# A modulation vector formed inside the MLP blocks: from TensorE products to VectorE row sums

## The chip, the core and the metric

The kernel runs on one core of a Trainium2 chip. The metric is the device time of one execution in microseconds (us); the time of a version is the median of its runs. Engines are named as in the profile: PE (TensorE matmul) and PEld (its weight loads), DVE (VectorE), ACT (ScalarE), POOL (GpSimd), SP (SyncE, which here only issues DMAs).

## The reference, cut to what matters

Two transformer blocks run one after the other on 1024 tokens of width 1024. The first has a convolution, a retention and a cross attention, and then an MLP of width 4096; the second is modulated by a vector, and has windowed attention and 16 experts. What the change touches is that vector and, around it, the retention and the MLP of the first block:

```
mod   = silu(c)     @ w_ada + b_ada     # 1024 by 6144, used as six rows of 1024
mod_c = silu(c_ctx) @ w_ada + b_ada     # only its first two rows are used later
h = h + square(relu(rmsnorm(h, g) @ up_w)) @ down_w   # first block's MLP
...
second block: modulate(rmsnorm(x, g_mix), shift = mod[0], scale = mod[1]), ...
```

All is float32. Products of activations and weights are taken as three products of float32r halves: `hi*hi + hi*lo + lo*hi`, where ACT makes the `hi` of a weight by a copy and DVE the `lo` by a subtraction.

## The kernel before

The program is written by hand as one instruction stream for each engine, with semaphores between them; each engine works its own stream strictly in order. No scheduler moves anything.

**The retention stage** (lines 1603 to 1649 on PE, 825 to 841 on ACT, 1184 to 1245 on DVE) goes through eight chunks of 128 tokens. A chunk is a chain over three engines: PE transposes (L1613), ACT copies the keys (L828), DVE splits the query heads (`ret_a`, L1196 to L1199), PE forms the scores (L1621), DVE masks them (L1204), PE forms the output (L1627, L1635, L1639), DVE and ACT normalise it (`ret_b`, L1212 to L1231), PE transposes it back (L1648), ACT and DVE split it (L841, L1235). DVE has other work in the first five chunks: two convolution taps a chunk (`conv_tap`, L1154, four instructions each), one behind the masking and one behind `ret_b`.

The modulation vector is formed between these steps on PE: `ada_step` (L1588 to L1601) is called three times a chunk, once ahead of the scores and twice behind the output. Each of the 24 steps takes 1 MB of `w_ada` that SP has loaded into `w_raw` (L610), multiplies it by the two silu columns (four products of 512 columns, L1600), and every other step begins with the bias as a product of one row (L1597). ACT copies the twelve results out (L839), POOL stores them to `mod_rows` in DRAM (L702) and loads the bias pieces (L704). Behind the retention come two means over the convolution's channels (L1655, L1661), each 8 and 8 products.

**The MLP** goes through eight blocks of 512 hidden columns; blocks 1 to 6 are a hardware loop on every engine. In a block PE makes eight tiles of hidden rows (the up phase, `gemm_features`) and 16 tiles of output (the down phase, tiles q = 0 to 15, 12 products of 512 columns each), in four PSUM banks that go round. DVE adds each output tile to the residual (L1318), which frees its bank. At the end of a block ACT must split the next block's up weights (`split_hi`, L373, four quarters) and DVE subtract (`split_lo`, L380) before PE can begin. The first quarter may begin when the last tile no longer reads the first quarter of `w_hi`:

```
elif j < 3:  nc.scalar.wait_ge(w_used, off * 3 + 3 * (b - 1) + j + 1)   # set inside tile q = 15
else:        nc.scalar.wait_ge(acc_ready, off * 12 + LAST[b - 1] + 1)   # last quarter: tile finished
```

Before block 7 DVE forms the modulated gain (L1326) from `mod_rows`, which POOL loads as rows at the start of the MLP.

Of the kernel before, what the change touches and what calls it, by code (L numbers as in the profile page):

```python
# [56 lines left out]
CC2 = CM + 2 * P  # L57
CPERS = CC2 + 2 * NT * 32
RM = 0
# [8 lines left out]
def shape_constants():  # L68
# [12 lines left out]
    for n, f in enumerate((np.cos, np.sin)):  # L81
        t = f(ang).reshape(NT, P, 32).transpose(1, 0, 2).reshape(P, NT * 32)
        c[:, CC2 + n * NT * 32:CC2 + (n + 1) * NT * 32] = t
    r = np.zeros((P, RPERS), np.float64)
    g = 1.0 - 2.0 ** (-5.0 - np.arange(HR))
# [14 lines left out]
def build(nc, x, mem, positions, norm_mix_w, w_in, conv_w, conv_b, conv_ln_w, conv_ln_b, ret_gn_w, w_out,  # L100
# [67 lines left out]
    VEC = at("vector_rows", [37, 512], F32, O_T + 1088)  # L168
    BIAS = at("mod_bias", [1, 2, 512], F32, O_T + 1088)
    C8 = at("c_rows", [16, P], F32, O_T + 32 * 2 + 512)  # L170
# [5 lines left out]
    YST = at("ret_stats", [P, 4, 8], F32, o); o += 128  # L176
    MODB = at("mod_out", [2, 2, 512], F32, o); o += 4096
    assert o <= O_AH + 16 * K
# [26 lines left out]
    UL = at("hidden_lo", [P, 4, S], F32R, O_R + 16 * K)  # L205
    UF = at("hidden_f32", [P, 2, 512], F32, O_T)
    GF = at("gain_row_final", [P, D], F32, O_T + 4 * K)
    JUNK = at("squares_row", [P, D], F32, O_T)
# [57 lines left out]
    with ExitStack() as stack:  # L266
        def sem(name):
            return stack.enter_context(nc.semaphore(name))
# [264 lines left out]
        def residual_pe(b, n0, ni):  # L533
# [7 lines left out]

        ADA_STEPS = 2 * (6 * D // 512)
        ada_in = [sem("ada_in0"), sem("ada_in1")]
        bias_in, mod_made, mod_out = [sem("bias_in0"), sem("bias_in1")], sem("mod_made"), [sem("mod_out0"), sem("mod_out1")]
        ada_acc = sem("ada_acc")
        c_tp, c_silu = sem("c_transposed"), sem("c_silu")
# [3 lines left out]
        conv_n = sem("conv_ops")  # L550
        sg_ready, u_ready = sem("sigmoid_ready"), sem("conv_u_ready")
# [3 lines left out]
        ret_d, ret_sq, ret_sd, ret_yn, ret_ty, ret_hi, ret_lo, ret_gw = (  # L555
            sem(s) for s in ("ret_d", "ret_sq", "ret_sd", "ret_yn", "ret_ty", "ret_hi", "ret_lo", "ret_gw"))
        ln_mean, ln_d, ln_sq, ln_var, ln_sd, ln_yn, ln_silu, ln_hi, ln_lo = (
# [31 lines left out]
        def _(sp):  # L589
# [13 lines left out]

            for n in range(ADA_STEPS):
                block_, half = n // 2, n % 2
                if n < 2:
                    sp.wait_ge(w_ready, 4 * (B_WO - 1) + 2 * (half + 1))
                else:
                    sp.wait_ge(ada_acc, n - 1)
                sp.dma_start(raw[:, half, :, :], w_ada_2[0, 512 * half:512 * (half + 1), 512 * block_:512 * (block_ + 1)]  # L610
                             .rearrange("(k p) n -> p k n", p=P)).then_inc(ada_in[half], 16)
            sp.wait_ge(ada_acc, ADA_STEPS)
            load_blocks(B_WO, B_ML)
# [61 lines left out]
        def _(pool):  # L675
# [11 lines left out]
            with nc.allow_non_contiguous_dma(reason="1024 positions"):  # L687
                pool.dma_start(POS[:, :], positions[0].rearrange("(t p) -> p t", p=P)).then_inc(vec_in, 16)
            row(SINK[:, :], sink_2[0], vec_in)
            pool.memset(EPSC[:, :], EPS).then_inc(pad_done, 1)  # L690

# [4 lines left out]
            row(GNW[:, :], ret_gn_w, ret_in)  # L696

            for j in range(ADA_STEPS // 2 + 2):
                if j >= 2:
                    i = j - 2  # L700
                    pool.wait_ge(mod_made, i + 1)
                    pool.dma_start(mod_d[:, 512 * i:512 * (i + 1)], MODB[:, i % 2, :]).then_inc(mod_out[i % 2], 16)  # L702
                if j < ADA_STEPS // 2:
                    pool.dma_start(BIAS[:, j % 2, :], b_ada_2[:, 512 * j:512 * (j + 1)]).then_inc(bias_in[j % 2], 16)  # L704
            for n in range(2):
                pool.wait_ge(mod_out[n], 16 * (ADA_STEPS // 4))

# [12 lines left out]
            row(GAIN[:, :], norm_mlp_w, gain_in)  # L720
            pool.wait_ge(nm_tp, 2 * N_B2)
            row(GAIN[:, :], g_mix_2[0], mod_in)
            row(XN[:, 0, :], mod_d[0, D:2 * D], mod_in)
# [67 lines left out]
        def _(act):  # L791
# [32 lines left out]
            for t in range(NT):  # L824
# [8 lines left out]

                for j in range(ADA_STEPS // 2):
                    if 3 * t < 2 * j + 2 <= 3 * t + 3:
                        act.wait_ge(ada_acc, 2 * j + 2)
                        if j >= 2:
                            act.wait_ge(mod_out[j % 2], 16 * (j // 2))
                        act.activation(MODB[:, j % 2, :], BK[2 + j % 2][0:2, :], ACT.Copy).then_inc(mod_made, 1)  # L839
                act.wait_ge(ret_ty, t + 1)  # L840
# [9 lines left out]
            for n in range(2):  # L850
                act.wait_ge(mod_out[n], 16 * (ADA_STEPS // 4))
            for c in range(4):
# [81 lines left out]

            with act.Fori(0, NFB - 1) as f:
                mlp_block(f)
                split_hi(B_ML + 2, off=2 * f)
            mlp_block(NFB - 1)

# [149 lines left out]
        def _(dve):  # L1089
# [213 lines left out]
            def mlp_block(f, after=None):  # L1303
                for m in range(8):
# [7 lines left out]
                for q in range(16):  # L1312
                    if q == 15:
                        split_lo(B_ML + 2, off=2 * f)
                    n = T_ML + 8 + q
                    dve.wait_ge(acc_ready, f * 24 + n + 1)
                    xs = X[:, q // 2, 512 * (q % 2):512 * (q % 2 + 1)]
                    dve.tensor_tensor(xs, xs, acc(n), ALU.add).then_inc(acc_dve, 1)  # L1318
                    if after is not None and q % 2 == 1:
                        after(q // 2)  # L1320

            def two_norms(t):

                if 1 <= t <= NT:
                    plain_rows(t - 1, X[:, t - 1, :])
# [5 lines left out]
            dve.sem_inc(u_lo, 2)  # L1331
            with dve.Fori(0, NFB - 1) as f:
                mlp_block(f)

            dve.wait_ge(mod_in, 64)
            dve.scalar_tensor_tensor(out=GAIN[:, :], in0=XN[:, 0, :], scalar=1.0, in1=GAIN[:, :], op0=ALU.add,
                                     op1=ALU.mult).then_inc(gain_made, 1)
            dve.wait_ge(gain_made, 1)
            mlp_block(NFB - 1, after=two_norms)
# [231 lines left out]
        def _(pe):  # L1571
# [17 lines left out]

            def ada_step(n):  # L1590
                j, half = n // 2, n % 2
                if half == 0:
                    if j >= 2:
                        pe.wait_ge(mod_made, j - 1)
                    pe.wait_ge(bias_in[j % 2], 16 * (j // 2 + 1))

                    pe.matmul(BK[2 + j % 2][0:2, :], RC[0:1, RB:RB + 2], BIAS[:, j % 2, :], start=True, stop=False)  # L1597
                pe.wait_ge(ada_in[half], 16 * (j + 1))
                for k in range(4):
                    m = pe.matmul(BK[2 + j % 2][0:2, :], CS[:, :, 4 * half + k], raw[:, half, k, :], start=False,  # L1600
                                  stop=(half == 1 and k == 3))  # L1601
                m.then_inc(ada_acc, 1)


            pe.wait_ge(ret_in, 32)
            for t in range(NT):
# [44 lines left out]
            pe.wait_ge(conv_n, 4 * TAPS)  # L1651
            pe.wait_ge(mod_made, ADA_STEPS // 2)
            for h in range(2):
# [83 lines left out]

            def mlp_block(f, after=None, first=False):
                if first:
# [3 lines left out]
                for q in range(16):  # L1743
# [19 lines left out]
            with pe.Fori(1, NFB - 1) as f:  # L1763
                mlp_block(f)
            mlp_block(NFB - 1, after=lambda t: norm_transpose(N_B2 + t - 3) if t >= 3 else None)
# [214 lines left out]
```

## Time and profile before

| | us |
|---|---|
| median of 3 runs (2886.95 to 2890.45) | 2889.46 |
| the profiled execution, its own time | 2888.26 |
| its span, first to last instruction | 2886.4 |
| retention, first to last chunk | 270.6 to 453.6 |
| one MLP block in the loop, e.g. | 978.5 to 1066.9 |

The profiled execution's time is 1.86 us more than its span, and 1.2 us less than the median. Time is read from the chain that ended last: where PE is on it, work on other engines costs nothing, and a gap of PE counts in full.

### The profile page before, as it was taken

The page shows a single profiled execution, that of the slowest core. Times are in us where ns is not written, and L with a number is a line of the kernel's source. Part 1 is how long each engine was busy: PE and PEld are TensorE (multiplying, and loading weights), DVE is VectorE, ACT ScalarE, POOL GpSimd, SP SyncE. Part 2 cuts the span into 40 slices and gives each one's busy share as a digit, 9 for nine tenths or more (in the row PEclk, how much of TensorE's full clock was granted, in tenths as well). Part 3 has the DMA queues.
Part 4 walks back from the last instruction along what each step waited for, and adds up shares of the span by engine and source line. Part 5 has one row for each costly group of instructions (what it writes and reads, how often), then busy time and mean ns, then how long its engine had stood idle before and what let it go on. Part 6 is the DMA issues. An engine that isn't in the chain of part 4 may idle for free.

```text
span 2886.4 us, 30174 instructions
## 1 busy us (share of the span) xinstructions
PE 2640.9 (91%) x12235; PEld 2056.0 (71%) x12235; DVE 1446.9 (50%) x1844; ACT 868.2 (30%) x1241; POOL 106.9 (4%) x154
## 2 busy tenths in 40 slices
PE   6999886999999999999999889999980999999994
PEld 5886333888888888888888678799870666667661
DVE  4299765332534233332335741566459755555552
ACT  4111113242523111221113321233152444444441
POOL 0000000000000000000000100000010000000001
PEclk9999898999999999999999999999985999999997
DMA  3101344013012110110111310100143799999985
GB/s 133 59 30 65 127 141 173 30 66 117 30 37 72 46 58 29 58 58 29 58 50 38 110 59 32 71 1 1 74 190 129 278 370 367 366 365 363 365 289 189
DMA packets 117788, 369.75 MB, mean 128 GB/s; under 512 B 6069, under 2 KB 7109, under 8 KB 117696
## 3 DMA queue, kind: packets, MB, share of 16 engines
q1 hardware_dynamic: 100688, 309.88, 29.0%
q0 software_dynamic: 17008, 58.58, 6.3%
q8 instruction: 67, 1.10, 0.2%
q14 instruction: 25, 0.20, 0.0%
HBM read 343.21 MB, written 25.21 MB: 128 GB/s over the span
## 4 chain that ended last, share of the span: by engine, by line
PE 84%; DVE 10%; ACT 3%; DMA 2%; issue 1%; POOL 0%; DVEq 0%; ACTq 0%; POOLq 0%
PE banks L386 21%; PE banks L387 20%; PE banks L388 20%; PE banks L1902 7%; DVE conv_out L1154 3%; PE banks L1845 2%; DVE w_lo L380 1%; PE banks L461 1%; PE banks L1600 1%; PE banks L1835 1%; PE banks L1821 1%; PE banks L1826 1%; PE banks L1726 1%; PE banks L1705 1%; ACT w_hi L373 1%
## 5 line engine op out<-in xcount | busy, mean ns | idle before, releaser
L1535 DVE TENSOR_TENSOR expert_w_lo<-expert_w,expert_w_hi 128x2048 fp32r<-128x2048 f32 x128 | 287.1, 2286 | 220.5 <-ACT expert_w_hi L1047 220.2
L386 PE MATMUL banks<-act_hi,w_hi 128*128 128x512 f32 x960 | 376.8, 393 | 10.0 <-DVE vectors_T L1100 7.3
L387 PE MATMUL banks<-act_lo,w_hi 128*128 128x512 f32 x960 | 375.2, 391 | 0.0
L388 PE MATMUL banks<-act_hi,w_lo 128*128 128x512 f32 x960 | 375.0, 391 | 0.0
L373 ACT ACTIVATE w_hi<-w_raw 128x1024 fp32r<-128x1024 f32 x152 | 156.8, 1057 | 583.1 <-PE banks L388 578.5
L386 PE MATMUL banks<-w_hi,act_hi 128*128 128x512 f32 (+1 forms) x704 | 274.5, 390 | 29.7 <-DVE act_lo L1263 17.1
L1047 ACT ACTIVATE expert_w_hi<-expert_w 128x2048 fp32r<-128x2048 f32 x128 | 237.5, 1905 | 175.8 <-DMA expert_w<-in_w_gate 77.0
L380 DVE TENSOR_TENSOR w_lo<-w_raw,w_hi 128x1024 fp32r<-128x1024 f32 x152 | 181.4, 1223 | 200.6 <-ACT w_hi L373 196.0
L387 PE MATMUL banks<-w_lo,act_hi 128*128 128x512 f32 (+1 forms) x704 | 270.8, 385 | 0.0
L388 PE MATMUL banks<-w_hi,act_lo 128*128 128x512 f32 (+1 forms) x704 | 270.7, 384 | 0.0
L1902 PE MATMUL banks<-expert_w,expert_hidden_T 128*128 128x512 f32 x512 | 222.7, 593 | 1.9 <-ACT expert_hidden_T L1076 1.1
L386 PEld LDWEIGHTS banks<-act_hi,w_hi 128*128 128x128 f32 x960 | 181.3, 189 | 50.5 <-issue 8.2
L388 PEld LDWEIGHTS banks<-act_hi,w_lo 128*128 128x128 f32 x960 | 181.2, 189 | 38.0
L387 PEld LDWEIGHTS banks<-act_lo,w_hi 128*128 128x128 f32 x960 | 181.2, 189 | 37.2
L386 PE MATMUL banks<-expert_w_hi,expert_rows_T_hi 128*128 128x512 f32 x512 | 202.8, 396 | 2.4 <-DVE expert_rows_T_lo L1539 2.4
L386 PE MATMUL banks<-w_hi,hidden_hi 128*128 128x512 f32 x512 | 200.6, 392 | 2.8 <-DVE w_lo L380 2.8
L387 PE MATMUL banks<-expert_w_lo,expert_rows_T_hi 128*128 128x512 f32 x512 | 200.9, 392 | 0.0
L388 PE MATMUL banks<-expert_w_hi,expert_rows_T_lo 128*128 128x512 f32 x512 | 200.9, 392 | 0.0
L388 PE MATMUL banks<-w_hi,hidden_lo 128*128 128x512 f32 x512 | 199.3, 389 | 0.0
L387 PE MATMUL banks<-w_lo,hidden_hi 128*128 128x512 f32 x512 | 199.3, 389 | 0.0
L1318 DVE TENSOR_TENSOR x_tokens<-x_tokens,banks 128x512 f32<-128x512 f32 x128 | 87.6, 686 | 201.4 <-PE banks L388 201.3
L1902 PEld LDWEIGHTS banks<-expert_w,expert_hidden_T 128*128 128x128 f32 x512 | 96.0, 190 | 117.4 <-issue 114.3
(313 smaller groups left out, 3787.8 us busy)
## 6 DMA issues: line engine op xcount, KB each, us to landing
expert_w<-in_w_gate SPq DMA_DIRECT2D x32, 2048.0 KB, 10.0
expert_w<-in_w_up SPq DMA_DIRECT2D x32, 2048.0 KB, 10.2
expert_w<-in_w_down SPq DMA_DIRECT2D x32, 2048.0 KB, 7.9
w_raw<-in_w_ada SPq DMA_DIRECT2D x24, 1024.0 KB, 5.1
w_raw<-in_w_in SPq DMA_DIRECT2D x18, 1024.0 KB, 5.3
w_raw<-in_mlp_up_w SPq DMA_DIRECT2D x16, 1024.0 KB, 5.5
w_raw<-in_mlp_down_w SPq DMA_DIRECT2D x16, 1024.0 KB, 5.0
w_raw<-in_w_out SPq DMA_DIRECT2D x8, 1024.0 KB, 5.3
```

What stands on the lines that cost most here:

```text
L373: nc.scalar.activation(WH[:, 2 * j:2 * j + 2, 0:width], raw[:, half, 2 * (j % 2):2 * (j % 2) + 2, 0:width], ACT.Copy).then_inc(w_hi, 1)
L380: nc.vector.tensor_tensor(WL[:, 2 * j:2 * j + 2, 0:width], raw[:, j // 2, 2 * (j % 2):2 * (j % 2) + 2, 0:width], WH[:, 2 * j:2 * j + 2, 0: ...
L386: nc.tensor.matmul(o_, lh, rh, start=start, stop=False)
L387: nc.tensor.matmul(o_, lh, rl, start=False, stop=False)
L388: return nc.tensor.matmul(o_, ll, rh, start=False, stop=stop)
L461: m = nc.tensor.transpose(BK[4 + q % banks][:, c * P:(c + 1) * P], XN[:, i % 2, k * P:(k + 1) * P], IDN)
L1047: act.activation(EWH[slot][:, 2 * j:2 * j + 2, :], EW[slot][:, 2 * j:2 * j + 2, :], ACT.Copy).then_inc(w_hi, 1)
L1154: i_ = dve.scalar_tensor_tensor(out=YC[:, c, :], in0=src, scalar=w, in1=YC[:, c, :], op0=ALU.mult, op1=ALU.add)
L1318: dve.tensor_tensor(xs, xs, acc(n), ALU.add).then_inc(acc_dve, 1)
L1535: dve.tensor_tensor(EWL[slot][:, c, :], EW[slot][:, c, :], EWH[slot][:, c, :], ALU.subtract).then_inc(w_ready, 1)
L1845: m = pe.matmul(BK[6 + t % 2][:, AD * h:AD * (h + 1)], PT2[y % 2][:, n * P:(n + 1) * P], V2[:, kt, 64 * (h // 4):64 * (h // 4) + 64], star ...
L1902: m = pe.matmul(PAIR[pair][:, 512 * half:512 * (half + 1)], lhs[:, k, :], EW[slot + k // 4][:, k % 4, 512 * half:512 * (half + 1)], start= ...
```

## The change

The 24 `ada_step`s leave the retention, with SP's 24 loads, ACT's 12 copies and POOL's 12 bias loads and 12 stores there. In their place, in MLP blocks 1 to 6:

- POOL loads `w_ada` in pieces of two row groups by 512 columns (512 KB), eight a block into two slots; a slot is loaded again when DVE has used it (`ada_free`).
- DVE multiplies a piece by the silu column of each row group and adds it to a 128 by 512 sum (`ada_piece`): in blocks 1 and 2 for both vectors, 32 instructions a block, in blocks 3 to 6 for one, 16. The pieces stand behind the residuals of tiles 0, 2, 4, 6, 7, 9, 11 and 13.
- PE adds the 128 partitions with a two-column selector (`mod_sum`), one float32 product of 512 columns for each vector, behind tile 10 and behind tile 15.
- ACT copies the result out (`mod_copy`), twice, behind the block's hidden tiles and ahead of the split of the next block's up weights.
- POOL stores it with an accumulating DMA on top of the bias, which it has written to `mod_rows` at the program's start. The rows are loaded, and the gain formed on DVE, within the last blocks instead of before.

```diff
 @@ SP
-            for n in range(ADA_STEPS):
...
-                sp.dma_start(raw[:, half, :, :], w_ada_2[0, 512 * half:512 * (half + 1), 512 * block_:512 * (block_ + 1)]
-                             .rearrange("(k p) n -> p k n", p=P)).then_inc(ada_in[half], 16)
 @@ POOL
+            def ada_loads(f, first=False):
+                for i in range(8):
+                    if not first:
+                        pool.wait_ge(ada_free, 8 * (f - 1) + (i - 1))
...
+                    pool.dma_start(ADR[:, i % 2, :, :], w_ada_2[0, P * k:P * (k + 2), bass.ds(1024 * (f - 1) + 512 * (i // 4), 512)]
...
+                    if i == 1 and not first:
+                        mod_store(f - 1, 1)
+                mod_store(f, 0)
 @@ ACT, retention
-                for j in range(ADA_STEPS // 2):
...
-                        act.activation(MODB[:, j % 2, :], BK[2 + j % 2][0:2, :], ACT.Copy).then_inc(mod_made, 1)
 @@ ACT, MLP
+            def mod_copy(f, i, first=False):
+                act.wait_ge(ada_acc, 2 * (f - 1) + (i + 1))
+                if not first:
+                    act.wait_ge(mod_out[i], 16 * (f - 1))
+                act.activation(MODB[:, i, :], BK[6 + i][0:2, :], ACT.Copy).then_inc(mod_made, 1)
+            def with_ada(f, first=False):
                 mlp_block(f)
+                for i in range(2):
+                    mod_copy(f, i, first)
                 split_hi(B_ML + 2, off=2 * f)
 @@ DVE
+            ADA_AT = [0, 2, 4, 6, 7, 9, 11, 13]
+            def ada_piece(f, i, both, first=False):
...
+                dve.wait_ge(ada_in[i % 2], 64 * (f - 1) + 16 * (i // 2 + 1))
...
+                for k in (kk, kk + 1):
+                    for v in vs:
+                        w, sums = ADR[:, i % 2, k % 2, :], ADS[:, blk, v, :]
+                        if k == 0:
+                            ins = dve.tensor_scalar(sums, w, CS[:, v, k:k + 1], None, ALU.mult)
+                        else:
+                            dve.wait_ge(ada_n, done + (len(vs) * (k - 1) + v + 1))
+                            ins = dve.scalar_tensor_tensor(out=sums, in0=w, scalar=CS[:, v, k:k + 1], in1=sums,
+                                                           op0=ALU.mult, op1=ALU.add)
+                        ins.then_inc(ada_n, 1)
 @@ PE, retention
-                ada_step(3 * t)
...
-                ada_step(3 * t + 1)
-                ada_step(3 * t + 2)
 @@ PE, MLP
+            def mod_sum(f, i, both, first=False):
...
+                for v in range(2 if both else 1):
+                    m = pe.matmul(BK[6 + i][0:2, :], CST[:, CSEL + v:CSEL + v + 2], ADS[:, i, v, :], start=(v == 0),
+                                  stop=(v == 1 or not both))
+                m.then_inc(ada_acc, 1)
...
+                    if both is not None and q in (10, 15):
+                        mod_sum(f, int(q == 15), both, ada_first)
```

How the instructions stand, engine by engine. PE in the second chunk of the retention, before (`w_raw` holds `w_ada`, `silu_c` the two columns):

```order
L1613 MATMUL banks<-consts_sb,ret_qk 128x128 x4
L1600 MATMUL banks<-w_raw,silu_c 2x512 x4
L1621 MATMUL banks<-ret_q_heads,ret_k_T 128x512 x2
L1627 MATMUL banks<-ret_v,ret_k_decayed 128x256 x2
L1635 MATMUL banks<-ret_state,ret_q_decayed 128x256 x2
L1639 MATMUL banks<-ret_v,ret_scores 128x64 x8
L1597 MATMUL banks<-mod_bias,ret_consts 2x512
L1600 MATMUL banks<-w_raw,silu_c 2x512 x8
L1648 MATMUL banks<-consts_sb,ret_y 128x128 x4
```

and the same chunk now:

```order
L1649 MATMUL banks<-consts_sb,ret_qk 128x128 x4
L1656 MATMUL banks<-ret_q_heads,ret_k_T 128x512 x2
L1662 MATMUL banks<-ret_v,ret_k_decayed 128x256 x2
L1670 MATMUL banks<-ret_state,ret_q_decayed 128x256 x2
L1674 MATMUL banks<-ret_v,ret_scores 128x64 x8
L1681 MATMUL banks<-consts_sb,ret_y 128x128 x4
```

The rows on `silu_c` and `mod_bias` are gone, and nothing of PE stands between the retention's own steps.

ACT at the end of an MLP block in the loop, before (the last hidden tile, then the split of the next block's up weights):

```order
L922 ACTIVATE hidden_hi<-hidden_f_113 128x512 x2
L367 REGISTER_ALU
L369 REGISTER_ALU
L373 ACTIVATE w_hi<-w_raw 128x1024
L369 REGISTER_ALU
L373 ACTIVATE w_hi<-w_raw 128x1024
```

and now:

```order
L929 ACTIVATE hidden_hi<-hidden_f_111 128x512 x2
L944 ISA
L946 REGISTER_ALU
L947 ACTIVATE mod_out<-banks 2x512
L944 REGISTER_ALU
L947 ACTIVATE mod_out<-banks 2x512
L370 REGISTER_ALU
L372 REGISTER_ALU
L376 ACTIVATE w_hi<-w_raw 128x1024
```

Two copies of `mod_out` now stand ahead of the first quarter of `w_hi`; the second waits for the sum behind tile 15.

PE at the end of a block of the loop that sums one vector, now (`ada_sums` are DVE's sums, `consts_sb` holds the selector); before, the products of the next block follow the last `hidden_lo` row directly:

```order
L389 MATMUL banks<-w_hi,hidden_hi 128x512
L390 MATMUL banks<-w_lo,hidden_hi 128x512
L391 MATMUL banks<-w_hi,hidden_lo 128x512
L1775 REGISTER_ALU
L1779 MATMUL banks<-ada_sums,consts_sb 2x512
L1813 REGISTER_ALU
L1813 COMPARE_AND_BRANCH
L389 MATMUL banks<-act_hi,w_hi 128x512
```

One product has come in between the last tile of a block and the first of the next.

## Rows read from the trace of the kernel before

**Rows 1.** The page: span, and the chain that ended last, by engine

```profile
span 2886.4 us, 30174 instructions
...
PE 84%; DVE 10%; ACT 3%; DMA 2%; issue 1%; POOL 0%; DVEq 0%; ACTq 0%; POOLq 0%
```

**Rows 2.** Stretches: length, busy us (instructions) per engine, granted clock, DMA share, GB/s

```profile
348.00:370.60 22.60, 17.09 (x59) 6.54 (x57) 19.25 (x28) 2.86 (x6) 1.98 (x4) 0.94 0.44 140
...
978.00:1066.00 88.00, 87.28 (x384) 71.76 (x384) 30.32 (x41) 16.71 (x25) 0.00 (x0) 1.00 0.14 48
```

**Rows 3.** Waits within the retention: waiter, releaser, total us, times, longest

```profile
DVE ret_scores L1204 <- PE banks L1621: 34.5, 8, 6.7
```

**Rows 4.** Timeline of DVE, chunks 1, 2 and 5: start, length, [idle before <- releaser]

```profile
302.26 1.29 DVE L1204 TENSOR_TENSOR ret_scores<-banks,ret_consts 128x512 f32<-128x512 f32 x2 [2.08 <-PE banks L1621]
303.47 4.87 DVE L1154 SCALAR_TENSOR_TENSOR conv_out<-conv_in,vectors_T,conv_out 128x1024 f32<-128x1024 f32 x4
...
329.44 1.29 DVE L1204 TENSOR_TENSOR ret_scores<-banks,ret_consts 128x512 f32<-128x512 f32 x2 [6.68 <-PE banks L1621]
...
402.42 1.29 DVE L1204 TENSOR_TENSOR ret_scores<-banks,ret_consts 128x512 f32<-128x512 f32 x2 [3.65 <-PE banks L1621]
```

**Rows 5.** Timeline of PE in the retention and the means behind it

```profile
293.00 1.11 PE L1648 MATMUL banks<-consts_sb,ret_y 128*128 128x128 f32 x4 [2.45 <-DVE ret_y L1231]
...
342.75 0.65 PE L1648 MATMUL banks<-consts_sb,ret_y 128*128 128x128 f32 x4 [1.89 <-DVE ret_y L1231]
...
349.99 1.98 PE L1621 MATMUL banks<-ret_q_heads,ret_k_T 128*128 128x512 f32 x4 [0.93 <-DVE ret_k_decayed L1199]
...
398.83 3.56 PE L1621 MATMUL banks<-ret_q_heads,ret_k_T 128*128 128x512 f32 x4 [2.63 <-DVE ret_k_decayed L1199]
402.22 1.03 PE L1627 MATMUL banks<-ret_v,ret_k_decayed 128*128 128x256 f32 x4
...
403.95 1.89 PE L1639 MATMUL banks<-ret_v,ret_scores 128*128 128x64 f32 x16
...
406.72 7.03 PE L1600 MATMUL banks<-w_raw,silu_c 128*2 128x512 f32 x16
...
452.46 7.10 PE L1655 MATMUL banks<-conv_out,consts_sb 128*128 128x512 f32 x16 [0.18 <-ACT mod_out L839]
466.16 9.16 PE L1661 MATMUL banks<-conv_squares,consts_sb 128*128 128x512 f32 x16 [6.59 <-ACT conv_squares L846]
```

**Rows 6.** Timeline of ACT: a copy of the vector behind the products above

```profile
413.78 0.59 ACT L839 ACTIVATE mod_out<-banks 2x512 f32<-2x512 f32 x1 [2.57 <-PE banks L1600]
```

**Rows 7.** Timeline of PE, ACT and DVE from one MLP block to the next

```profile
1064.55 3.90 ACT L373 ACTIVATE w_hi<-w_raw 128x1024 fp32r<-128x1024 f32 x4 [38.56 <-PE banks L388]
...
1065.64 4.63 DVE L380 TENSOR_TENSOR w_lo<-w_raw,w_hi 128x1024 fp32r<-128x1024 f32 x4 [1.08 <-ACT w_hi L373]
...
1066.16 0.39 PE L388 MATMUL banks<-w_hi,hidden_lo 128*128 128x512 f32 x1
...
1066.92 0.50 PE L386 MATMUL banks<-act_hi,w_hi 128*128 128x512 f32 x1 [0.37 <-DVE w_lo L380]
```

**Rows 8.** Timeline of PE where the MLP ends and the second block begins

```profile
1604.52 0.77 PE L386 MATMUL banks<-w_hi,act_hi 128*128 128x512 f32 x1 [3.03 <-DVE w_lo L380]
```

**Rows 9.** The chain behind it, in order of time: start, length, engine and line

```profile
1605.28 0.43 PE banks L387
...
1610.40 0.26 PE banks L387
1610.67 0.23 PE banks L388
```

**Rows 10.** Timeline of DVE: a residual in the down phase, a 512-column step in the retention

```profile
1050.27 0.69 DVE L1318 TENSOR_TENSOR x_tokens<-x_tokens,banks 128x512 f32<-128x512 f32 x1 [2.03 <-PE banks L388]
...
411.01 0.69 DVE L1229 TENSOR_TENSOR ret_y<-ret_y,ret_stats 128x512 f32<-128x512 f32 x1
```

**Rows 11.** DMA issues of POOL: size, median us from issue to landing

```profile
x_tokens<-in_x POOLq DMA_DIRECT2D x8, 512.0 KB, 7.4
...
x_between_blocks<-x_tokens POOLq DMA_DIRECT2D x8, 512.0 KB, 11.6
```

More of the change, by code:

```diff
@@ L57 @@
 CC2 = CM + 2 * P
-CPERS = CC2 + 2 * NT * 32
+CSEL = CC2 + 2 * NT * 32
+CPERS = CSEL + 8
 RM = 0
@@ L689, in _ @@
             row(SINK[:, :], sink_2[0], vec_in)
+            for v in range(2):
+                pool.dma_start(mod_d[v:v + 1, :], b_ada_2).then_inc(bias_in, 16)
             pool.memset(EPSC[:, :], EPS).then_inc(pad_done, 1)
@@ L933, in mlp_block @@
                 hidden_hi(7, f)
-            with act.Fori(0, NFB - 1) as f:
+            def mod_copy(f, i, first=False):
[4 more added lines that the diff above has]
+            def with_ada(f, first=False):
                 mlp_block(f)
+                for i in range(2):
+                    mod_copy(f, i, first)
                 split_hi(B_ML + 2, off=2 * f)
+            mlp_block(0)
+            split_hi(B_ML + 2)
+            with_ada(1, first=True)
+            with act.Fori(2, NFB - 1) as f:
+                with_ada(f)
             mlp_block(NFB - 1)
@@ L1301, in hidden_lo, with mlp_block @@
                                   ALU.subtract).then_inc(u_lo, 1)
-            def mlp_block(f, after=None):
+            def ada_piece(f, i, both, first=False):
+                blk, kk = i // 4, 2 * (i % 4)
+                vs = range(2) if both else range(1)
+                done = (f - 1) * 32 + 16 * blk if both else (f - 1 - ADA_BOTH) * 16 + (32 * ADA_BOTH + 8 * blk)
+                dve.wait_ge(ada_in[i % 2], 64 * (f - 1) + 16 * (i // 2 + 1))
+                if i % 4 == 0 and not first:
+                    dve.wait_ge(ada_acc, 2 * (f - 1) + (blk - 1))
+                for k in (kk, kk + 1):
[8 more added lines that the diff above has]
+                        ins.then_inc(ada_n, 1)
+                dve.wait_ge(ada_n, done + len(vs) * (kk + 2))
+                dve.sem_inc(ada_free, 1)
+            def mlp_block(f, after=None, both=None, first=False):
                 for m in range(8):
@@ L1320, in mlp_block @@
                         after(q // 2)
+                    if both is not None and q in ADA_AT:
+                        ada_piece(f, ADA_AT.index(q), both, first)
             def two_norms(t):
+                if t == 0:
+                    dve.wait_ge(mod_in, 64)
+                    dve.scalar_tensor_tensor(out=GAIN[:, :], in0=XN[:, 0, :], scalar=1.0, in1=GAIN[:, :], op0=ALU.add,
+                                             op1=ALU.mult).then_inc(gain_made, 1)
+                    dve.wait_ge(gain_made, 1)
                 if 1 <= t <= NT:
@@ L1331, in _ @@
             dve.sem_inc(u_lo, 2)
[L1332 to L1338, printed above, removed]
+            mlp_block(0)
+            mlp_block(1, both=True, first=True)
+            with dve.Fori(2, 1 + ADA_BOTH) as f:
+                mlp_block(f, both=True)
+            with dve.Fori(1 + ADA_BOTH, NFB - 1) as f:
+                mlp_block(f, both=False)
             mlp_block(NFB - 1, after=two_norms)
@@ L1588, in _ @@
             gemm_tokens(4, T_G)
[L1590 to L1602, printed above, removed]
             pe.wait_ge(ret_in, 32)
@@ L1736, in first_hidden, with mlp_block @@
                     pe.wait_ge(nm_lo, 2 * (N_MLP + 8))
-            def mlp_block(f, after=None, first=False):
+            def mod_sum(f, i, both, first=False):
+                if both:
+                    pe.wait_ge(ada_n, 32 * (f - 1) + 16 * (i + 1))
+                else:
+                    pe.wait_ge(ada_n, 16 * (f - 1 - ADA_BOTH) + (32 * ADA_BOTH + 8 * (i + 1)))
+                if not first:
+                    pe.wait_ge(mod_made, 2 * (f - 1) + (i - 1))
+                for v in range(2 if both else 1):
+                    m = pe.matmul(BK[6 + i][0:2, :], CST[:, CSEL + v:CSEL + v + 2], ADS[:, i, v, :], start=(v == 0),
+                                  stop=(v == 1 or not both))
+                m.then_inc(ada_acc, 1)
+            def mlp_block(f, after=None, first=False, both=None, ada_first=False):
                 if first:
```

63 lines of the change are left out of this document (31 added, 32 removed).

## The prediction

> **What bounds the kernel now.** I read the chain that ended last first: PE holds 84% of it and DVE 10% [rows 1]. The change touches two stages, and they have different limits, so I read the busy time by stretch next [rows 2]. In a retention chunk with convolution taps DVE is busy 19.25 of 22.6 us, and PE waits for it; in an MLP block PE is busy 87.3 of 88.0 us at the full clock and DVE 30.3. So work leaves a stage where PE has room and enters one where PE has none. What remains is to see what the retention gives back, and what the MLP pays, at each place where an engine waits.
>
> **The retention: what goes.** All that PE's `ada_step`s can cost here passes through one wait: DVE waits for the scores (L1204 on L1621), 34.5 us over eight chunks [rows 3]. Where no step is in the way the wait is 2.08 us (chunk 1: the score product itself), where a step is queued ahead of it 6.68 (chunk 2) [rows 4]. Eight waits of 2.08 are 16.6, so at best 34.5 - 16.6 = 17.9 us go. The steps behind the output are hidden by the taps and `ret_b` in any case; that is why 24 steps of some 3.4 us (16 records in 7.03 us [rows 5]) are worth so little here.
>
> **The retention: what comes back.** The 2.08 holds only at the full clock. The score product takes 1.98 us after a short gap of PE, and 3.56 after a gap of 2.63 us, the records twice as far apart: the lower of the two levels, 1.2 instead of 2.4 GHz [rows 5]; DVE's wait is then 3.65 [rows 4]. Without the steps PE has nothing to do while DVE runs a tap (4.87 us [rows 4]) or `ret_b`, which is longer than that gap, ahead of every score product. I therefore take 3.65 in all eight chunks: 29.2 us, and the saving shrinks to 34.5 - 29.2 = 5.3. In chunks 0 to 4 the output products behind the scores lie beside a tap and cost nothing; at the low level throughout they would take twice the 3.5 us from 402.22 to the end of L1639 [rows 5], 7.0, against mask and tap of 1.29 + 4.87 [rows 4], so about 1 us a chunk at most. In chunks 5 to 7 there is no tap: these products cost from 0 (in chunk 5 the level was back at 402.22, when the scores ended) to 3.5 more. I take 1.0 a chunk, near that row, 3.0 in all. The transposes back (L1648) go from 0.65 to 1.11 [rows 5], 0.46 in three chunks, 1.4. The first mean behind the retention (L1655, 7.10 at full level) can come to what L1661 takes after a gap, 9.16 [rows 5]; half of that time is hidden behind DVE's subtractions, and I take 1.0 of 0 to 2.1. Sum: -5.3 + 3.0 + 1.4 + 1.0 = +0.1. The ends are -17.9 (clock always full) and -5.3 + 5.0 + 10.5 + 1.4 + 2.1 = +13.7 (low level wherever it can be).
>
> The Trainium skill, page "TensorE: Matmul & The Clock Gate", section "HAM oscillation — how this bites in real kernels", has a loop that idles between bursts pay the lower clock at the start of every burst. The trace bears this out for single gaps [rows 5]; taken for each of the six block ends below as well, with the full price of [rows 8, 9], it would add 7.2 to my sum, some 2936 in all.
>
> SP's 24 loads, ACT's 12 copies and POOL's 24 transfers also leave, and the weights behind the retention are loaded early. None of these ends a wait on the path that isn't ended by DVE or PE anyway; I cost this at nothing.
>
> **The MLP: products on PE.** A float32 product of 512 columns with two stationary columns comes as two records; 16 records end 7.03 us after the first starts, the last being 0.59 long, so 0.86 us a product [rows 5]. Blocks 1 and 2 have four such products, blocks 3 to 6 two: 16 products, 13.8 us, all on PE's path, with no gap to take them.
>
> **The MLP: the end of a block.** This is the larger term. Now ACT starts the next block's first quarter of `w_hi` at 1064.55, inside tile 15; DVE follows at 1065.64, PE's next product starts at 1066.92, and PE's last one is issued until 1066.16 + 0.23 = 1066.39 [rows 7], so PE loses 0.5. From start of the split to PE it is 2.37 us. After the change ACT works in order, and the second `mod_copy` stands ahead of that split. It waits for the sum behind tile 15. For one vector: the product ends 0.86 + 0.16 us after 1066.39 (its last record outlasts its spacing by 0.16), at 1067.41; ACT starts 0.03 us later, as 413.75 to 413.78 does [rows 5, 6], copies for 0.59, and splits from 1068.03; PE resumes at 1070.40 instead of 1066.92: +3.48. For two vectors +4.34. In them one and two of the 0.86s above are contained. With the product behind tile 10 a block costs 4.34 (one vector) or 6.06 (two): 4 x 4.34 + 2 x 6.06 = 29.5 us.
>
> **The MLP: the clock after the gap.** PE then stands still for 1070.40 - 1067.25 = 3.15 us. The nearest row is the end of the MLP, where PE waits 3.03 us for the same two splits [rows 8]: 13 products follow 0.43 apart until 1610.40, and then 0.23 [rows 9]; 5.9 us instead of 3.0, so 2.9 lost. The gap of 2.63 cost 1.6 (3.56 against 1.98), and one of 1.89 nothing [rows 5]. Six block ends at 0 to 2.9 are 0 to 17.4. I take 1.7 each, 10.2: the mean of the two that fell, 2.25, for three ends in four.
>
> **The MLP: DVE, POOL and DMA.** A 512-column step takes 0.69 us, with what lies between two of them at most 0.75 [rows 10]. A piece is four steps in blocks 1 and 2, some 3 us, or two. DVE idles 2.03 of each 2.72 us between residuals [rows 10], pieces come two tiles apart with one exception, and four PSUM banks let a residual be late by about two tiles. So the sums themselves are hidden. Piece i's load starts when piece i - 2 is used, 8 to 11 us ahead of its place; a 512 KB load by POOL landed in 7.4 us, at worst 11.6 [rows 11]. At 7.4 it is in time. Behind a late load stand DVE's residuals, and PE behind them; this is a rival. The gain formed in block 7 is one more DVE step at tile 1, where DVE has room; its rows land with 40 us to spare.
>
> **Sum.** 2888.3 (the profiled execution) + 0.1 + 29.5 + 10.2 = 2928.1; the median stands 1.2 higher: 2929.
>
> **Rivals.**
> *The clock stays up.* If short bursts suffice to hold the full level, the retention gives 17.9 and the block ends cost only the stop: 2889.5 - 17.9 + 29.5 = 2901. Against it: a level fell in the rows after each gap over 2.4 us that I looked at, in the retention and behind the MLP [rows 5, 8]. With the full level in the retention alone it would be 2911.
> *PE does not stop at block ends* (the other side: not slower). Place: the six block ends. Price: only PE's added products, 13.8, if the split of the next weights were not held up by the copy; with the clock up, 2889.5 - 17.9 + 13.8 = 2885, no change by measure. It decides where ACT reaches the first quarter of `w_hi` before PE has finished tile 15, as now (1064.55 against 1066.39 [rows 7]). Against it: the order on ACT puts two copies ahead of the split. For it only that 84 us of PE records (12 times 7.03) leave the retention.
> *The loads are late.* At 11.6 us [rows 11] a slot takes 11.6 + 3 in a cycle of some 11 us, so the sixth piece behind the two loaded ahead is about 3 x 3.6 = 11 us late, less the 5 us that the sum behind tile 15 can wait: 4 to 6 us a block, some 25 in all: 2954. The Trainium skill, page "SBUF — State Buffer", section "🔬 SBUF: two separate sides", says that DMAs issued by POOL starve while DVE runs an instruction in a mode that takes both ports. By it, only the first step of each sum would hold a load up, by under a microsecond, since the others read two tensors. No run here shows it for such loads.
>
> **How the numbers follow.** Chances: my forecast 0.72 (2912 to 2946), clock up in part or wholly 0.12 (2901 to 2912), loads late 0.11 (2946 to 2965), no stop at block ends 0.05 (2880 to 2895). Of the first I keep all, of the second the upper half, and little of the third: 2907 to 2947. A measurement of this kernel can tell about 0.2%, 5.8 us, from no change. Faster by more: 0.02, half of the last rival; within: 0.03; slower: 0.95.
>
> **What would show it.** In the profile after: L1204's waits sum to about 29 us and not 17; granted clock of the chunks below 0.8; each of blocks 1 to 6 4 to 9 us longer than 88.4; ACT's split at a block end starting some 3.5 us later relative to PE's last product, and PE waiting 3.1 us for DVE's `w_lo` there; low clock after some of these gaps. I am wrong if the split starts inside tile 15 as before, if the retention is over 10 us shorter, or if DVE waits long for `ada_w`.

## The result, and the profile after

The changed kernel takes 2926.4 us (median of 4 runs, 2925.14 to 2927.14) against 2888.52 beside it (2886.95 to 2890.45): ratio 1.013, 95% interval 1.0113 to 1.0148. It is slower by 38 us, where 2929 was forecast. All numbers of its trace are from an execution of 2925.14 us.

The page of the changed kernel, span and chain by engine, as in [rows 1]:

```profile
span 2923.5 us, 30086 instructions
...
PE 81%; DVE 13%; ACT 3%; DMA 1%; issue 1%; POOL 0%; ACTq 0%; DVEq 0%; POOLq 0%
```

PE lost three points of the chain and DVE won three. That alone doesn't say where the 37.1 us of span went; the two stages do.

**The retention.** DVE's waits there (waiter, releaser, total us, times, longest), which answer [rows 3]:

```profile
DVE ret_scores L1226 <- PE banks L1656: 30.1, 8, 3.9
DVE ret_kv L1234 <- PE banks L1674: 7.9, 3, 3.1
...
DVE act_lo L1257 <- ACT act_hi L850: 5.5, 3, 1.8
DVE conv_out L1274 <- PE banks L1687: 4.4, 2, 3.4
```

24 steps of PE's work are gone, and DVE still waits 30.1 of the 34.5 us for the scores. In the kernel before the other three rows read 6.5, 5.6 and 3.5, so 1.4 comes back at the output, nothing at the transposes back and 0.9 at the means. Together: -4.4 + 1.4 - 0.1 + 0.9 = -2.2. The wait behind the second mean grew as well, from 6.0 to 6.4.

PE in the retention, at the end of the first chunk, in the second, and at the first mean (start, length, idle before), which answers [rows 5]:

```profile
290.36 1.11 PE L1681 MATMUL banks<-consts_sb,ret_y 128*128 128x128 f32 x4 [9.68 <-DVE ret_y L1253]
...
297.60 3.78 PE L1656 MATMUL banks<-ret_q_heads,ret_k_T 128*128 128x512 f32 x4 [5.28 <-DVE ret_k_decayed L1221]
...
449.19 8.41 PE L1687 MATMUL banks<-conv_out,consts_sb 128*128 128x512 f32 x16
```

PE now stands still for 9.7 and 5.3 us where steps used to fill its time, and what follows each of these gaps runs at the lower level. The scores take 3.78 us; the same chunk's took 1.98 before. The transposes take 1.11, as they did in this place before, behind a wait of 2.45 [rows 5]; but now they take 1.11 or 1.12 in every chunk, where from chunk 1 on they took 0.65 or 0.66. The fourth chunk as a stretch, to be read as [rows 2], where its granted clock was 0.94:

```profile
344.50:367.00 22.50, 9.00 (x36) 6.35 (x36) 17.56 (x25) 1.91 (x4) 0.00 (x0) 0.65 0.00 0
```

**The end of an MLP block.** PE, ACT and DVE where block 1 becomes block 2, which answers [rows 7], in three timelines:

```profile
1064.85 1.88 PE L1779 MATMUL banks<-ada_sums,consts_sb 128*2 128x512 f32 x4
1069.70 0.70 PE L389 MATMUL banks<-act_hi,w_hi 128*128 128x512 f32 x1 [2.98 <-DVE w_lo L383]
```

```profile
1066.76 0.59 ACT L947 ACTIVATE mod_out<-banks 2x512 f32<-2x512 f32 x1 [15.04 <-PE banks L1779]
1067.26 3.88 ACT L376 ACTIVATE w_hi<-w_raw 128x1024 fp32r<-128x1024 f32 x4
```

```profile
1068.33 4.63 DVE L383 TENSOR_TENSOR w_lo<-w_raw,w_hi 128x1024 fp32r<-128x1024 f32 x4 [4.63 <-ACT w_hi L376]
```

The order is the forecast one: sum on PE, copy on ACT, split on ACT, subtraction on DVE, PE. The split starts 0.5 us after PE's last product instead of 1.8 ahead of its end, and PE stops for 2.98 us.

The six block ends as stretches: length, busy us (instructions) of PE, PEld, DVE, ACT and POOL, then granted clock, DMA share, GB/s:

```profile
1069.70:1073.10 3.40, 3.40 (x8) 2.71 (x9) 3.40 (x4) 1.44 (x2) 0.00 (x0) 0.51 0.27 60
1165.00:1172.00 7.00, 5.94 (x14) 4.68 (x15) 5.01 (x5) 2.59 (x3) 0.46 (x1) 0.52 0.53 180
1262.00:1265.40 3.40, 3.40 (x15) 2.78 (x16) 3.40 (x4) 1.51 (x2) 0.00 (x0) 1.00 0.33 65
1356.00:1360.00 4.00, 4.00 (x13) 3.09 (x12) 3.01 (x4) 0.59 (x1) 0.00 (x0) 0.57 0.54 208
1449.70:1453.00 3.30, 3.27 (x14) 2.74 (x15) 3.30 (x4) 1.56 (x2) 0.00 (x0) 1.00 0.32 42
1543.90:1547.30 3.40, 3.40 (x10) 2.67 (x9) 2.82 (x3) 0.41 (x1) 1.97 (x4) 0.55 0.58 159
```

Behind four of the six stops the clock is at or near its lower level, behind two it is at full. What the low stretches lose is about PE's busy time in them times what is missing of the clock: 3.40 x 0.49 + 5.94 x 0.48 + 4.00 x 0.43 + 3.40 x 0.45 = 7.8 us. (In the second, PE's stop lasts until 1166.06, so its length would count too much.)

**The MLP as a whole** is best read by two rows of PE, its first product and the first one behind it (start first):

```profile
885.28 0.47 PE L389 MATMUL banks<-act_hi,w_hi 128*128 128x512 f32 x1
...
1640.03 0.77 PE L389 MATMUL banks<-w_hi,act_hi 128*128 128x512 f32 x1 [3.03 <-DVE w_lo L383]
```

The same first product of the kernel before (its end is in [rows 8], at 1604.52):

```profile
889.06 0.47 PE L386 MATMUL banks<-act_hi,w_hi 128*128 128x512 f32 x1
```

The MLP went from 1604.52 - 889.06 = 715.5 us to 1640.03 - 885.28 = 754.8: +39.3. It began 3.8 us earlier, and the stages behind it make up the rest of the 37.1.

**DVE's steps and POOL's loads**: the group of the adding steps in the MLP, the one wait that they cause, and the page's row on the loads, which answers [rows 11]:

```profile
L1342 DVE SCALAR_TENSOR_TENSOR ada_sums<-ada_w,silu_c,ada_sums 128x512 f32<-128x512 f32 x112 | 80.4, 747 | 1.1
```

```profile
DVE x_tokens L1363 <- DVE ada_sums L1342: 2.8, 16, 0.5
```

```profile
ada_w<-in_w_ada POOLq DMA_DIRECT2D x48, 512.0 KB, 4.1
```

A step takes 747 ns, and residuals stand 2.8 us in all behind the steps, which the PSUM banks absorb. The loads landed in 4.1 us, sooner than the 7.4 reckoned with.

### The profile page after: what moved, and what is told of

The parts are those of the page before. It is cut to its first block, busy times and chain, and to the rows that moved or that the text cites. A ratio compares the mean times of both kernels' runs of the same rounds, so it can differ in the third digit from the quotient of the medians.

```text
span 2923.5 us, 30086 instructions
## 1 busy us (share of the span) xinstructions
PE 2577.0 (88%) x12051; PEld 2056.0 (70%) x12051; DVE 1529.6 (52%) x1972; ACT 868.7 (30%) x1241; POOL 141.3 (5%) x192
## 3 DMA queue, kind: packets, MB, share of 16 engines
q8 instruction: 71, 1.16, 0.2%
## 4 chain that ended last, share of the span: by engine, by line
PE 81%; DVE 13%; ACT 3%; DMA 1%; issue 1%; POOL 0%; ACTq 0%; DVEq 0%; POOLq 0%
PE banks L389 20%; PE banks L390 20%; PE banks L391 20%; PE banks L1952 7%; DVE conv_out L1176 4%; PE banks L1895 2%; DVE w_lo L383 2%; PE banks L464 1%; PE banks L1885 1%; PE banks L1871 1%; PE banks L1656 1%; PE banks L1876 1%; PE banks L1758 1%; PE banks L1737 1%; ACT w_hi L376 1%
## 5 line engine op out<-in xcount | busy, mean ns | idle before, releaser
L389 PEld LDWEIGHTS banks<-w_hi,act_hi 128*128 128x128 f32 x704 | 134.2, 191 | 55.2 <-DVE act_lo L1285 16.5
```

Of the source, the lines that this page charges most:

```text
L389: nc.tensor.matmul(o_, lh, rh, start=start, stop=False)
```

## The experiments

The theory under test was the forecast's: the retention gives back next to nothing because the clock falls there, and the MLP pays for products, a stop at each block end, and a clock that falls behind some of the stops. Lengths of the MLP are taken as above. All ratios are to the kernel before, with 95% intervals; its medians beside these runs are 2888.24 (first four) and 2888.89 (last four).

### The retention alone

Of the changed kernel everything of the modulation vector leaves the MLP (loads, steps, sums, copies, stores), so that `mod_rows` holds the bias alone:

```diff
-                for i in range(2):
-                    mod_copy(f, i, first)
...
-                    if both is not None and q in ADA_AT:
-                        ada_piece(f, ADA_AT.index(q), both, first)
...
-                    if both is not None and q in (10, 15):
-                        mod_sum(f, int(q == 15), both, ada_first)
```

> The changed kernel without anything of the modulation in the MLP (no loads, sums, products, copies, accumulating stores; the modulation rows hold the bias alone): only what the change does to the retention is left. My theory: the retention gives back little, since PE falls to the low clock there; the product behind it starts 3.0 us earlier in the trace after (489.4 against 492.4), so 2885 to 2887 us. Rival (the retention gives the whole 17.9 us of its waits, and the MLP costs over 50): 2868 to 2873 us.

Measured: 2885.64 us, ratio 0.9991 (0.9982 to 1.0001). First product of the MLP and first one behind it:

```profile
884.70 0.47 PE L389 MATMUL banks<-act_hi,w_hi 128*128 128x512 f32 x1
...
1600.24 0.47 PE L389 MATMUL banks<-w_hi,act_hi 128*128 128x512 f32 x1 [3.03 <-DVE w_lo L383]
```

The MLP takes 715.5 us as before, so the emptied retention is worth 2.6 us by the medians; by the interval it lies between 5.2 and nothing. The rival of 17.9 us is out.

### The sums without what reads them

The 48 loads and 128 DVE steps stay; PE's sums, ACT's copies and POOL's stores go, and with them DVE's waits for the sums; `mod_rows` again holds the bias alone:

```diff
-                for i in range(2):
-                    mod_copy(f, i, first)
...
-                    if both is not None and q in (10, 15):
-                        mod_sum(f, int(q == 15), both, ada_first)
```

> The changed kernel with its 48 loads and 128 DVE steps, but without the products that add the partitions, the ACT copies and the stores (the modulation rows hold the bias alone). My theory: the DVE steps and loads are hidden beside PE, so it stands within 3 us of the kernel that leaves them out too: 2885 to 2889 us. Rival (DVE's sums or POOL's loads hold up the residuals, and PE behind them): most of the 38 us that the change costs is still there, 2910 to 2926 us.

Measured: 2885.8 us, ratio 0.9993 (0.9983 to 1.0002).

```profile
885.65 0.47 PE L389 MATMUL banks<-act_hi,w_hi 128*128 128x512 f32 x1
...
1601.21 0.47 PE L389 MATMUL banks<-w_hi,act_hi 128*128 128x512 f32 x1 [3.03 <-DVE w_lo L383]
```

The MLP takes 715.6 us. The 128 DVE steps and 24 MB of loads cost nothing that the rows show (0.1 us); all 39 us hang on the 16 products, the 12 copies and what waits for them.

### The split ahead of the second copy

```diff
-                for i in range(2):
-                    mod_copy(f, i, first)
+                mod_copy(f, 0, first)
                 split_hi(B_ML + 2, off=2 * f)
+                mod_copy(f, 1, first)
```

> The changed kernel with one edit: ACT splits the next block's up weights first and makes the second copy of the vector behind it. My theory: the stop of PE at six block ends goes (3.48 and 4.34 us fall to what the product behind tile 15 costs beyond the 0.5 us that PE waits there anyway, 0.3 and 1.2), 19 us, and with it the low clock behind it, 8 to 10 us: 2926 - 28 = 2898 us (2894 to 2902). Rival (what counts is PE's 16 added products wherever they stand, 13.8 us, and the order on ACT is hidden): 2922 to 2927 us.

Measured: 2902.02 us, ratio 1.0046 (1.003 to 1.0063), 24.4 less than the changed kernel. ACT at the first block end, and PE's first and last products:

```profile
1065.25 3.90 ACT L376 ACTIVATE w_hi<-w_raw 128x1024 fp32r<-128x1024 f32 x4 [11.26 <-PE banks L391]
1069.06 0.57 ACT L947 ACTIVATE mod_out<-banks 2x512 f32<-2x512 f32 x1
```

```profile
887.56 0.47 PE L389 MATMUL banks<-act_hi,w_hi 128*128 128x512 f32 x1
...
1616.47 0.47 PE L389 MATMUL banks<-w_hi,act_hi 128*128 128x512 f32 x1 [3.04 <-DVE w_lo L383]
```

The split starts inside tile 15 again, PE never stops, and the MLP takes 728.9 us. So the copy's place costs 754.8 - 728.9 = 25.9, and the products as such 728.9 - 715.5 = 13.4. The time is 4 us above the number expected, just past the upper end of its range. In this execution the MLP began at 887.56, 2.3 us later than in the changed kernel with the same instructions ahead of it; an execution varies by that much before the MLP. The rest is in the products. The chain around a two-vector sum and a one-vector sum (start, length):

```profile
1051.56 1.81 PE banks L1779 x4
1053.37 0.43 PE banks L389
1053.79 0.23 PE banks L390
...
1249.88 0.95 PE banks L1779 x2
1250.83 0.43 PE banks L389
```

A sum takes 1.81 or 0.95, and the first float32r product behind it 0.43 instead of 0.23: 2.01 and 1.15 in all, where 1.72 and 0.86 were counted, 0.29 more for each of the twelve. Four at 2.01 and eight at 1.15 are 17.2 us. That the MLP grew by 13.4 leaves 3.8, some 0.6 for each of the six block ends, where the sum covers the short gap that stood there.

### Something for PE to do in the stop

Three products on constants, which nobody reads, follow each sum behind tile 15. The stop is as long as before, but PE isn't idle in it:

```diff
+                        if q == 15:
+                            for _ in range(3):
+                                pe.matmul(BK[4][0:2, :], CST[:, CSEL:CSEL + 2], CST[:, 0:512], start=True, stop=True)
```

> The changed kernel with three products on constants, read by nobody, behind the sum at each of the six block ends: 2.6 us of PE work inside its gap of 3.15 us, the order on ACT as in the change. My theory: the gap stays but the level does not fall, so the part of the loss that is the clock goes, some 8 to 10 us: 2916 to 2919 us. Rival (the stop alone costs, and the level has no part in it): 2925 to 2928 us; were the products on the path: 2930 or more.

Measured: 2915.76 us, ratio 1.0095 (1.0078 to 1.0111), 10.6 less than the changed kernel. The first block end, and the MLP's two products:

```profile
1066.87 2.74 PE L1810 MATMUL banks<-consts_sb 128*2 128x512 f32 x6
1070.01 0.47 PE L389 MATMUL banks<-act_hi,w_hi 128*128 128x512 f32 x1 [0.40 <-DVE w_lo L383]
1070.32 0.40 PE L390 MATMUL banks<-act_lo,w_hi 128*128 128x512 f32 x1
1070.55 0.39 PE L391 MATMUL banks<-act_hi,w_lo 128*128 128x512 f32 x1
```

```profile
885.64 0.47 PE L389 MATMUL banks<-act_hi,w_hi 128*128 128x512 f32 x1
...
1632.35 0.47 PE L389 MATMUL banks<-w_hi,act_hi 128*128 128x512 f32 x1 [3.03 <-DVE w_lo L383]
```

The first products of the next block start 0.31 apart and then 0.23: full clock. The MLP takes 746.7 us. Of the 25.9 us of the copy's place, 754.8 - 746.7 = 8.1 are the clock (7.8 by the stretches above) and 746.7 - 728.9 = 17.8 the stop itself, 6 x 3.0. (The medians make the clock 10.6, just over the 7 to 10 expected, and the two profiled executions 9.0; the rows of the MLP hold nothing of the other stages.)

### Something for PE to do in the retention

97 of the same products fill PE's gaps in the eight chunks: 10 behind the output of chunks 0 to 4 and 5 ahead of the scores of chunks 1 to 4, and fewer in the last three:

```diff
+                if t >= 1:
+                    keep_up(5 if t <= 4 else 2)
                 pe.wait_ge(ret_q, t + 1)
...
                 m.then_inc(ret_y, 1)
+                keep_up(10 if t <= 4 else 7)
```

> The changed kernel with products on constants, read by nobody, in PE's gaps of the retention: 10 behind the output and 5 ahead of the next scores in chunks 0 to 4, 7 and 2 in chunks 5 to 7, some 100 products in all, about as many as the change took out. My theory (the retention gives nothing back because PE falls to the low clock): DVE's waits for the scores fall from 30.1 to some 18 us (2.1 each, the first chunk still 3.9), the later steps get shorter too, together 12 to 16 us: 2911 to 2915 us, although PE does more. Rival (the chunks are DVE's, the clock has little part): 2924 to 2928 us, or more where the added products stand in the way.

Measured: 2912.5 us, ratio 1.0078 (1.0063 to 1.0094), 13.9 less than the changed kernel. DVE's wait for the scores, and the second chunk's scores on PE:

```profile
DVE ret_scores L1226 <- PE banks L1662: 20.2, 8, 3.9
```

```profile
297.59 1.98 PE L1662 MATMUL banks<-ret_q_heads,ret_k_T 128*128 128x512 f32 x4 [1.76 <-DVE ret_k_decayed L1221]
```

The wait falls from 30.1 to 20.2 (some 18 was expected), with 2.08 in six of eight chunks, because the scores take 1.98 us instead of 3.78. The kernel does more work on PE and is 14 us faster, so what kept the retention's saving away was the clock and not something else that DVE waits for. PE's first product behind the retention and the means starts at 476.09, against 489.40 in the changed kernel and 492.38 in the kernel before. With the clock mostly up, the retention without steps is thus worth 16.3 us, near the 17.9 that the forecast gave it at full level.

### Both

The split ahead of the second copy, and the products in the retention.

> Both edits in one: the next block's up weights split ahead of the second copy (alone 2902.0 us), and the products on constants in the retention's gaps. My theory: the two costs are in different stages and add, 2902 less 12 to 16: 2886 to 2890 us, level with the kernel before (2888). Rival (one takes the place of the other): 2896 to 2902 us.

Measured: 2886.33 us, ratio 0.999 (0.9981 to 0.9999). The two effects add: 2926.4 - 24.4 - 13.9 = 2888.1. With two more edits the change is back where the kernel before stood.

### Only the store of the bias

If the steps themselves cost so little in the retention, what made DVE wait 34.5 us there? In the kernel before, PE ahead of the scores of chunk 2:

```profile
319.14 1.86 PE L1597 MATMUL banks<-mod_bias,ret_consts 1*2 1x512 f32 x2 [2.47 <-DMA mod_bias<-in_b_ada]
320.93 6.57 PE L1600 MATMUL banks<-w_raw,silu_c 128*2 128x512 f32 x8
327.42 1.98 PE L1621 MATMUL banks<-ret_q_heads,ret_k_T 128*128 128x512 f32 x4
```

PE waits 2.47 us for a bias piece of 512 elements, then runs the bias product in 1.86 and the step in 6.57, at or near the lower level (1.01 and 3.60 are what they take elsewhere in the stage). So one part of the change was put into the kernel before alone: the steps stay in the retention, the bias goes to DRAM first and the results are added to it by the store.

```diff
+            for v in range(2):
+                pool.dma_start(mod_d[v:v + 1, :], b_ada_2).then_inc(bias_in, 16)
...
-                    pool.dma_start(mod_d[:, 512 * i:512 * (i + 1)], MODB[:, i % 2, :]).then_inc(mod_out[i % 2], 16)
+                pool.dma_start(mod_d[:, 512 * i:512 * (i + 1)], MODB[:, i % 2, :], accum_op=ALU.add).then_inc(mod_out[i % 2], 16)
...
-                    pe.wait_ge(bias_in[j % 2], 16 * (j // 2 + 1))
-
-                    pe.matmul(BK[2 + j % 2][0:2, :], RC[0:1, RB:RB + 2], BIAS[:, j % 2, :], start=True, stop=False)
```

> The kernel before with one part of the change alone: the bias by an accumulating store on rows written at the start, so that PE's steps no longer begin with a product that waits for a bias piece; the products stay in the retention. My theory: in chunks 2, 4 and 6 the step ahead of the scores no longer waits for POOL's load, the level stays up there, and DVE's wait falls from 6.7, 5.8 and 4.9 us to 2.1, 2.1 and 2.7: 4.6 + 3.7 + 2.2 = 10.5, with some of PE's bias products in chunks 5 to 7 on top: 2888 - 11 = 2877 us (2874 to 2880). Rival (the steps themselves hold the scores up, or the accumulating stores are late and hold the copies up): 2886 to 2890 us.

Measured: 2876.38 us, ratio 0.9959 (0.9943 to 0.9974): 12.5 us faster than the kernel before. The wait for the scores:

```profile
DVE ret_scores L1204 <- PE banks L1618: 22.6, 8, 4.9
```

34.5 became 22.6, which is the gain. The twelve bias products, the waits for their loads (6.3 us of PE in three chunks) and the lower level behind these waits left together; how the 11.9 us divide among them was not tried.

### The first step moved behind the output

What still stands out is chunk 0, where a step is queued ahead of the scores (4.89 of the 22.6). On top of the last edit:

```diff
-                ada_step(3 * t)
+                if t >= 1:
+                    ada_step(3 * t)
...
                 m.then_inc(ret_y, 1)
+                if t == 0:
+                    ada_step(0)
```

> As the kernel before with the bias by an accumulating store, and the first step moved behind the output of chunk 0, so that nothing of PE stands ahead of the first scores. My theory: those start 4.5 us earlier at the low level, and DVE has its scores 3 us earlier: 2874 us (2870 to 2878), the fastest of all. Rival (three steps behind the first output hold up its transposes): no faster than with the bias alone.

Measured: 2873.77 us, ratio 0.995 (0.9937 to 0.9964), the fastest version here by its median, 15 us ahead of the kernel before and 53 ahead of the changed one. Its lead of 2.6 us over the version without this edit is small: the runs of the two overlap (2873.15 to 2876.18 against 2875.17 to 2879.21).

```profile
DVE ret_scores L1204 <- PE banks L1619: 20.4, 8, 3.9
```

The first chunk's scores now wait 3.89 at the lower level instead of 4.89 behind a step; 22.6 became 20.4: 1.0 of this is the first chunk's, the rest came in chunks 3, 5 and 6, and why was not tried.

## Why the prediction was right

| step | predicted, us | measured, us | by |
|---|---|---|---|
| retention and the means | +0.1 | -2.6 | the retention alone |
| DVE's sums and POOL's loads | 0 | 0.1 | the sums alone |
| products as such, gaps at block ends covered | 13.8 less 6 x 0.5 | 13.4 | split ahead of the second copy |
| PE's stop at six block ends | 6 x 3.15 | 17.8 | products in the stop |
| clock behind the stops | 10.2 | 8.1 | products in the stop |
| the MLP together | 39.7 | 39.3 | rows of PE |

The mechanism held step by step, but that the total came out within 3 us is partly luck: the products cost 2.6 us more than forecast, and the stop 1.1, the clock 2.1 and the retention 2.7 less.

- **Where the split goes.** The step on which the sign rested held to the row: the second copy waits for the sum behind tile 15 and holds up the next block's split. The stop is 2.88 to 2.98 us where 3.15 was worked out.
- **Products.** The term was mis-sized downwards, since each sum costs 0.29 us more than its records' 0.86 (first product behind it 0.43, not 0.23). It shows in the products' 13.4, where 10.8 would have come out; 0.29 for each of twelve would be 3.5, and the block ends' gaps gave back 0.6 each instead of 0.5.
- **Clock behind the stops.** Three ends in four were taken to fall, at 2.25 each; four of six fell, at 1.5 to 2.9 each. Within its bounds of 0 to 17.4, and 2 too high.
- **Retention.** The scores' wait was put at 29.2 and came to 30.1. What was mis-sized is the rest of what comes back: 3.0 was taken for the output in chunks 5 to 7, and DVE's wait there grew by 1.4; 1.4 for the transposes back, and DVE's wait for ACT behind them went from 5.6 to 5.5; the means cost 0.9 where 1.0 was taken (1.3 with the wait behind the second). The transposes are slower in the trace (1.11), but nothing that waits for them ended later, since something else left. In the kernel before, the steps behind the output were not hidden in chunks 5 to 7: in chunk 5 DVE had the normalised rows ready at 413.15, and PE came to them only at 413.68, straight from a step:

```profile
413.68 0.66 PE L1648 MATMUL banks<-consts_sb,ret_y 128*128 128x128 f32 x4
```

ACT then still made a copy of the vector [rows 6] before it read the transposes. From DVE's last step to its subtraction behind the transposes it was 1.85 us, and it is 1.84 now.

- **An error without consequence.** The prediction read the long waits of [rows 4] as a step queued ahead of the scores, and held that none of POOL's transfers ends a wait on the path that DVE or PE would not end anyway. The step was there, but in chunk 2 it came late because the bias came late, and PE stood still for POOL's bias loads in three chunks, 6.3 us in all. With the bias out of the way and all steps left in place, 11.9 of the 17.9 us that could go at best went. So the 17.9 were not a price of the steps, and the best part of this change needed no move to the MLP.
- **The rivals.** The clock did not stay up: it fell in all eight chunks of the retention and behind four of the MLP's six stops. PE's not stopping at block ends is what the third experiment makes of the kernel, and it gives +13.4 in the MLP, as that rival priced it. Late loads would have needed landings of 11.6; they took 4.1, and no wait of DVE in the MLP names a DMA.

The Trainium skill, page "SBUF — State Buffer", section "🔬 SBUF: two separate sides", has DMAs issued by POOL starve while DVE works in a mode that takes both ports. No run here shows that: the 48 loads landed in 4.1 us beside DVE's steps. Its page "TensorE: Matmul & The Clock Gate", section "HAM oscillation — how this bites in real kernels", has idle between bursts paid at the start of every burst. The retention agrees, with score products of 3.38 to 3.78 us in all eight chunks; the block ends agree in four cases of six.

## What to carry to other kernels

Before work is moved off a loaded engine, take the wait that it seems to cause and look at what the work itself waits for: here a small load and a small product ahead of it were most of the price, and removing them alone was worth 12.5 us. Work in a stage's gaps can be what keeps PE at full clock, so emptying the gaps may return nothing. Where an engine works strictly in order, put a small copy that waits for the end of one block behind the work that the next block waits for: that order alone was worth 24 us.

## What the runs showed of the hardware

- The same stop of PE does not always bring the clock down. Behind 2.88 us at 1261.98 it stayed at full; behind 2.88 us at 1355.06 the granted clock of the 4 us from 1356 on was 0.57. In this second case the row shows the first product at full speed, so the clock fell after PE had resumed:

```profile
1355.06 0.50 PE L389 MATMUL banks<-act_hi,w_hi 128*128 128x512 f32 x1 [2.88 <-DVE w_lo L383]
1355.40 0.39 PE L390 MATMUL banks<-act_lo,w_hi 128*128 128x512 f32 x1
```

The stop of 3.03 or 3.04 us at the MLP's end shows the same. The product behind it took 0.77 before [rows 8] and in the changed kernel, where the level was already down. It took 0.47 in the four experiments whose rows of it stand above, but in three of these (the retention alone, the sums without readers, the products in the stop) the level fell all the same, 1.0 to 1.5 us after PE had resumed. This row of the retention alone, 1.5 us behind the product at 1600.24, is already at the lower level:

```profile
1601.72 0.63 PE L389 MATMUL banks<-w_hi,act_hi 128*128 128x512 f32 x1
```

Of the four, only the split ahead of the second copy stayed at full there. So the first product behind a stop doesn't tell whether the clock falls. What decides it was not found; the forecast could give such ends only as a share of those that fall.

- Products that nobody reads can pay for themselves: the MLP still lost some 40 us (871.80 to 1627.29, 755.5 us), and the kernel was 13.9 us faster for products in the retention's gaps.
- One or two float32 products put between float32r products cost some 0.3 us beyond their own 0.86 each, 0.2 of it in the first product behind them. All twelve places of the third experiment show it, at 2.01 for two and 1.14 to 1.16 for one. The forecast had looked only at float32 products in a row.
